# Sample scores: the rotary part as one product of stacked high and low parts, the sample steps two parts later, and the sums of x in another order

### What is the reference?

```
def mla_attend(q_lat, q_rope, ckv, krope, q_pos, k_pos):
    s = einsum('bqhr,bkr->bhqk', q_lat, ckv) + einsum('bqhd,bkd->bhqk', q_rope, krope)
    s = s * MLA_SCALE                       # and a mask by chunks
    p = softmax(s, axis=-1)
    return einsum('bhqk,bkr->bqhr', p, ckv)
```

```
    m = sigmoid(ga) * y_a + sigmoid(gb) * y_b + sigmoid(gc) * y_c
```

### What does the change do?

The rotary product of the scores gets other operands. `kr4` and `q4` are fp32r tensors of 128 rows in four bands of 32: `kr4` holds the keys' high part, their low part, the high part again and the low part again; `q4` the queries' high part twice and their low part twice. One product over 128 rows gives the sum of the four partial products. ScalarE writes the high bands: two copies where there was one, for each half of the cached keys and for the new keys, and three copies for the queries (`queries_hi`). VectorE writes the low bands with two subtractions each: for the new keys (`new_lo`), the queries (`queries_lo`) and each half of the cached keys (`rope_lo`). The two memsets go, as no row is padding any more. The bank of transposed rotary keys is now given back by VectorE, after its subtractions, and no longer by ScalarE.

In `MA_STEPS` the transposes of rotary keys move one part forward, and the scores and all that follows them two parts back. The due times of the sums of x and of their high and low parts get tables of their own, `SUMS_AT` and `BLOCKS_AT`.

```diff
-MA_STEPS = {"keys0": 0, "keys1": 2, "rope_keys": 5, "scores0": 9, "probs0": 18, "scores1": 19, "values0": 21, "heads0": 23, "probs1": 28,
-            "values1": 30, "heads1": 32}
+MA_STEPS = {"keys0": 0, "keys1": 2, "rope_keys": 4, "scores0": 11, "probs0": 20, "scores1": 21, "values0": 23, "heads0": 25, "probs1": 30,
+            "values1": 32, "heads1": 34}
+SUMS_AT = (0.3, 1.8, 3.3, 7.5, 8.4, 9.3, 10.2, 11.1, 12.0, 12.9)
+BLOCKS_AT = (14.6, 17.0, 18.5, 20.5)
...
             if i == 0:
                 other("ACT", end + MA_DUE["keys_out"] + MA_DUE["new_keys"], "new_keys")
+                other("DVE", end + MA_DUE["keys_out"] + MA_DUE["new_lo"], "new_lo")
+                other("ACT", end + MA_DUE["queries_hi"], "queries_hi")
+                other("DVE", end + MA_DUE["queries_lo"], "queries_lo")
         elif step == "rope_keys":
             other("ACT", end + MA_DUE["rope_out"], "rope_out")
+            other("DVE", end + MA_DUE["rope_lo"], "rope_lo")
...
     for j in range(GATE_SUMS):
-        other("DVE", MA_DUE["block_sum"] + 1.5 * j, "block_sum", j)
+        other("DVE", SUMS_AT[j], "block_sum", j)
     for j in range(4):
-        other("ACT", MA_DUE["block_hi"] + 1.2 * j, "block_hi", j)
-        other("DVE", MA_DUE["block_lo"] + 1.2 * j, "block_lo", j)
+        other("ACT", BLOCKS_AT[j], "block_hi", j)
+        other("DVE", BLOCKS_AT[j] + MA_DUE["block_lo"], "block_lo", j)
...
-                pe.matmul(g[:, 0:n], qrs[:, e * P:(e + 1) * P], krTs[:, ks], start=False, stop=True).then_inc(*inc("group_ready"))
+                pe.matmul(g[:, 0:n], q4[:, e * P:(e + 1) * P], kr4[:, ks], start=False, stop=True).then_inc(*inc("group_ready"))
...
                 for h in range(2):
                     act.wait_ge(*group_ready(f"crT{h}", l))
-                    act.wait_ge(*at("s_fill", l, 3))
-                    copy(krTs[64:96, 512 * h:512 * h + 512], gbank(f"crT{h}")[0:ROPE, :]).then_inc(*group_free(f"crT{h}"))
+                    act.wait_ge(*at("s_fill", l, 1))
+                    copy(kr4[0:32, 512 * h:512 * h + 512], gbank(f"crT{h}")[0:ROPE, :])
+                    copy(kr4[64:96, 512 * h:512 * h + 512], gbank(f"crT{h}")[0:ROPE, :]).then_inc(*inc("c_new"))
+
+            def queries_hi():
+                act.wait_ge(*at("ql_rope", l, 8))
+                for r in (0, 32, 64):
+                    ins = copy(q4[r:r + 32, :], qrs[64:96, :])
+                ins.then_inc(*inc("c_new"))
...
-            dve.memset(qrs[:, :], 0.0).then_inc(*inc("s_fill"))
...
-            dve.memset(krTs[:, :], 0.0).then_inc(*inc("s_fill"))
...
+                elif step == "new_lo":
+                    dve.wait_ge(*at("c_new", l, 3))
+                    for r in (32, 96):
+                        ins = tt(kr4[r:r + 32, PAST:PAST + NS], krT[64:96, NP:T], f32(kr4[64:96, PAST:PAST + NS]), ALU.subtract)
+                    ins.then_inc(*inc("s_fill"))
+                elif step == "queries_lo":
+                    dve.wait_ge(*at("c_new", l, 4))
+                    for r in (96, 64):
+                        ins = tt(q4[r:r + 32, :], qrs[64:96, :], f32(q4[64:96, :]), ALU.subtract)
+                    ins.then_inc(*inc("s_fill"))
+                elif step == "rope_lo":
+                    for h in range(2):
+                        cols = slice(512 * h, 512 * h + 512)
+                        dve.wait_ge(*at("c_new", l, 5 + h))
+                        for r in (32, 96):
+                            ins = tt(kr4[r:r + 32, cols], gbank(f"crT{h}")[0:ROPE, :], f32(kr4[0:32, cols]), ALU.subtract)
+                        ins.then_inc(*group_free(f"crT{h}"))
```

More of the change, by code:

```diff
@@ L198, in unit_ma @@
     return MA_UNITS[n - U_MA]
-MA_STEPS = {"keys0": 0, "keys1": 2, "rope_keys": 5, "scores0": 9, "probs0": 18, "scores1": 19, "values0": 21, "heads0": 23, "probs1": 28,
-            "values1": 30, "heads1": 32}
-MA_DUE = {"keys_out": 0.6, "new_keys": 0.5, "rope_out": 0.8, "scores_out": 1.0, "exp": 4.8, "max": 3.6, "norm": 6.6, "fill": 1.0, "probs_out": 0.8,
+MA_STEPS = {"keys0": 0, "keys1": 2, "rope_keys": 4, "scores0": 11, "probs0": 20, "scores1": 21, "values0": 23, "heads0": 25, "probs1": 30,
+            "values1": 32, "heads1": 34}
+SUMS_AT = (0.3, 1.8, 3.3, 7.5, 8.4, 9.3, 10.2, 11.1, 12.0, 12.9)
+BLOCKS_AT = (14.6, 17.0, 18.5, 20.5)
+MA_DUE = {"keys_out": 0.6, "new_keys": 0.5, "new_lo": 1.2, "queries_hi": 3.2, "queries_lo": 4.2,
+          "rope_out": 0.8, "rope_lo": 1.7, "scores_out": 1.0, "exp": 4.8, "max": 3.6, "norm": 6.6, "fill": 1.0, "probs_out": 0.8,
           "values_out": 0.5, "heads_out": 1.2, "ya_hi0": 2.0, "ya_lo0": 3.4, "ya_hi1": 5.0, "ya_lo1": 6.4,
           "tanh": 0.3, "lo": 1.5, "merge": 0.3, "m_hi": 2.4, "m_lo": 3.6,
-          "block_sum": 0.3, "block_hi": 13.0, "block_lo": 14.4, "weight_hi": 0.3, "weight_lo": 1.5, "keep": 0.1, "last": 0.2, "pair_tanh": 3.0}
+          "block_lo": 1.4, "weight_hi": 0.3, "weight_lo": 1.5, "keep": 0.1, "last": 0.2, "pair_tanh": 3.0}
 KEPT = (0, 2, 3, 4)
@@ L442, in program @@
     uvr = at_off("uvr", 122496, [P, 2, HEADS * DV])
-    ckvT, krTs = at_off("ckvT", 51712, [P, 2, PAST + NS]), at_off("krTs", 60160, [P, PAST + NS])
+    ckvT, kr4 = at_off("ckvT", 51712, [P, 2, PAST + NS]), at_off("kr4", 60160, [P, PAST + NS], F32R)
+    q4 = at_off("q4", 119424, [P, HEADS * NS], F32R)
     ps = at_off("ps", 64384, [P, PAST + P])
@@ L491, in program @@
         "a_max": 32, "a_bias": 32, "a_inv": 32, "a_prob": 32,
-        "c_load": 32, "c_new": 3, "s_fill": 3, "s_fill2": 1, "s_max": 2, "s_bias": 2, "s_exp": 2, "s_inv": 2, "s_prob": 2,
+        "c_load": 32, "c_new": 6, "s_fill": 3, "s_fill2": 1, "s_max": 2, "s_bias": 2, "s_exp": 2, "s_inv": 2, "s_prob": 2,
         "ya_hi": 2, "ya_lo": 2, "mrg_t": 8, "mrg_m": 8, "m_hi": 8, "m_lo": 8,
@@ L1420, in sample_scores @@
                 pe.wait_ge(*group_freed("ql3", layer))
-                pe.wait_ge(*at("ql_rope", layer, 8))
+                pe.wait_ge(*at("s_fill", layer, 3))
                 pe.wait_ge(*group_freed("crT1", layer))
@@ L2673, in _ @@
                         copy(ckvT[:, k, PAST:PAST + NS], ckvn[:, k, NP:T]).then_inc(*inc("c_new"))
-                    act.wait_ge(*at("s_fill", l, 3))
-                    copy(krTs[64:96, PAST:PAST + NS], krT[64:96, NP:T]).then_inc(*inc("c_new"))
+                    copy(kr4[64:96, PAST:PAST + NS], krT[64:96, NP:T])
+                    copy(kr4[0:32, PAST:PAST + NS], krT[64:96, NP:T]).then_inc(*inc("c_new"))
+                elif step == "queries_hi":
+                    queries_hi()
                 elif step == "rope_out":
@@ L3665, in _ @@
                     tt(qp[64:96, j, :], qp[64:96, j, :], tmp[64:96, :], ALU.add).then_inc(*inc("q_turned"))
-                    if h == 0:
-                        dve.wait_ge(*at("s_fill", l, 1))
                     dve.wait_ge(*at("q_turned", l, h + 1))
@@ L3696, in sample_max @@
                     dve.wait_ge(*group_freed(f"ss{e}{c}", l))
-                dve.wait_ge(*(at("s_fill", l, 3) if e == 0 else at("s_fill2", l, 1)))
+                dve.wait_ge(*(at("s_fill", l, 1) if e == 0 else at("s_fill2", l, 1)))
                 dve.tensor_reduce(small[:, 56:57], ps[:, :], AX.X, ALU.max).then_inc(*inc("s_max"))
```

### What did one profiled run look like?

The page is one execution under the profiler, slowest core; times in us unless marked ns, Lnnn a source line. Parts: engine busy times, 40 slices in busy tenths (PEclk is TensorE's granted clock), DMA queues, the critical chain, the costliest instruction groups (busy, mean ns, idle before and its releaser), DMA issues.

```text
span 1945.4 us, 43326 instructions
## 1 busy us (share of the span) xinstructions
PE 1917.0 (99%) x17658; PEld 1831.5 (94%) x17658; DVE 1497.8 (77%) x2456; ACT 947.6 (49%) x1744; POOL 85.7 (4%) x99
## 2 busy tenths in 40 slices
PE   7999999999999999999999999999999999999998
PEld 6799998998999999999988999989989999999998
DVE  5698737777689998896778885487777899888774
ACT  5364235444544555564456522454455455556444
POOL 1000001000011000000110000010000200000101
PEclk9999999999999999999999999999999999999999
DMA  5243313221232233333423332132213332333331
GB/s 173 66 110 77 82 40 111 58 67 38 61 114 79 75 109 107 90 98 82 109 84 90 81 94 69 50 104 58 70 33 98 87 88 77 109 95 107 90 82 66
DMA packets 288275, 164.30 MB, mean 84 GB/s; under 512 B 9096, under 2 KB 279920, under 8 KB 288080
## 3 DMA queue, kind: packets, MB, share of 16 engines
q1 hardware_dynamic: 284048, 152.07, 28.4%
q0 software_dynamic: 3552, 8.36, 1.4%
q10 hardware_dynamic: 480, 1.13, 0.2%
HBM read 156.86 MB, written 4.66 MB: 83 GB/s over the span
## 4 chain that ended last, share of the span: by engine, by line
PE 94%; DVE 3%; ACT 1%; issue 1%; DMA 0%; DVEq 0%; ACTq 0%
PE acc L1083 37%; PE ring L1553 15%; PE acc L1069 8%; PE acc L1494 6%; PE ring L1103 5%; PE ring L1573 4%; PE acc L1553 4%; PE acc L1523 3%; PE ring L1377 2%; PE ring L1396 1%; DVE gsum L2891 1%; PE ring L1385 1%; PE ring L1447 1%; PE ring L1817 1%; DVE wlo L2891 1%
## 5 line engine op out<-in xcount | busy, mean ns | idle before, releaser
L2891 DVE TENSOR_TENSOR wlo<-raw,whi 128x512 fp32r<-128x512 f32 (+4 forms) x428 | 350.6, 826 | 158.7 <-ACT whi L1955 156.6
L1955 ACT ACTIVATE whi<-raw 128x512 fp32r<-128x512 f32 (+4 forms) x427 | 309.4, 734 | 293.3 <-PE acc L1083 209.6
L1083 PE MATMUL acc<-xh,whi 128*128 128x272 f32 x800 | 187.3, 315 | 3.1 <-DVE xl L2891 3.0
L1083 PE MATMUL acc<-xl,whi 128*128 128x272 f32 x800 | 165.5, 288 | 0.0
L1083 PE MATMUL acc<-xh,wlo 128*128 128x272 f32 x800 | 165.4, 288 | 0.0
L1553 PE MATMUL ring<-xb,whi 128*128 128x272 f32 x768 | 146.5, 288 | 2.2 <-ACT xf L1955 2.1
L1083 PEld LDWEIGHTS acc<-xh,whi 128*128 128x128 f32 x800 | 126.9, 189 | 18.6 <-issue 14.0
L1083 PEld LDWEIGHTS acc<-xh,wlo 128*128 128x128 f32 x800 | 126.0, 189 | 0.0
L1083 PEld LDWEIGHTS acc<-xl,whi 128*128 128x128 f32 x800 | 126.0, 189 | 0.0
L1553 PEld LDWEIGHTS ring<-xb,whi 128*128 128x128 f32 x768 | 120.4, 188 | 3.1 <-DVE wlo L2891 2.5
L1553 PE MATMUL ring<-xb,wlo 128*128 128x272 f32 x384 | 110.6, 288 | 0.0
(11 more groups left out here) (574 smaller groups left out, 5286.9 us busy)
## 6 DMA issues: line engine op xcount, KB each, us to landing
raw<-in_w_in_dram SPq DMA_DIRECT2D x104, 512.0 KB, 4.0
raw<-in_w_up_dram SPq DMA_DIRECT2D x88, 512.0 KB, 4.1
raw<-in_w_down_dram SPq DMA_DIRECT2D x32, 512.0 KB, 4.3
raw<-in_w_o_dram SPq DMA_DIRECT2D x16, 512.0 KB, 4.1
raw<-in_w_down_dram SPq DMA_DIRECT2D x16, 384.0 KB, 4.2
raw<-in_w_pc_dram SPq DMA_DIRECT2D x16, 256.0 KB, 2.8
raw<-in_w_pb_dram SPq DMA_DIRECT2D x16, 256.0 KB, 2.7
raw<-in_w_pa_dram SPq DMA_DIRECT2D x16, 256.0 KB, 2.8
```

What stands on the lines that cost most here:

```text
L1083: last = pe.matmul(dst[:, b * 512:b * 512 + HALF], w[:, c:c + P], x[:, k0 + a, b * HALF:(b + 1) * HALF], start=start and a == 0 and q == 0 ...
L1955: return act.activation(dst, src, ACT.Copy)
L2891: return dve.tensor_tensor(out, a, b, op)
```

### What were the times without the change?

| | |
|---|---|
| median of three runs | 1946.9 us (1946.86 to 1947.04) |
| the profiled execution | 1947.2 us |
| its span in the trace | 1945.4 us |
| TensorE busy | 1917.0 us, 99% of the span, 17,658 matmuls |
| VectorE busy | 1497.8 us, 77%, 2,456 instructions |
| ScalarE busy | 947.6 us, 49%, 1,744 instructions |
| GpSimd busy | 85.7 us, 4%, 99 instructions |
| mean granted clock of TensorE | 0.999 of full speed |

### What did the forecast say?

TensorE was taken to bound the kernel, its added waits rooted in VectorE's late sums; these outweighed shorter scores by 1.88 us a layer, +3.8 for two, on 1946.9 giving 1950.7, range 1948.6 to 1953.3.

### Did it help?

Change in run time: +0.27%.

The changed kernel takes 1952.33 us, the median of ten runs (1951.41 to 1954.06), against 1947.03 for the kernel before in ten runs (1946.86 to 1947.57). The ratio is 1.0027, with a 95% interval of 1.0018 to 1.0035: 5.3 us slower, a little over the 0.2% line in the middle, with that line inside the interval. The forecast was 1950.7, in a range of 1948.6 to 1953.3.

A forecast was written before the change was run, and what follows sets the result against it.

The forecast's parts named there:

- TensorE's saving: Rotary products in the scores become one record: each scores step 1.37 us shorter, 5.5 us over four if nothing waits.
- the two long waits: TensorE in merge A: 1.93 us before the second gate product for the tanh, 2.78 before the third for gs.
- The third wait: TensorE waits about 0.5 us before the first half's transposes, for VectorE's normalised probabilities.
- p2: Third gate product of the first pair; forecast to start at 480.19, after ScalarE's copy into gs.
- the clock drop: Rival, chance 0.15: waits before the second and third gate products lower TensorE's clock, 1.3 us a layer, 1953.3.
- the 0.61 us for 512 columns: Assumed VectorE time of one 512-column rotary subtraction; the four rotary subtractions were to cost 2.44 us.
- The 11.11 us of instructions: VectorE's 11 remaining sums and weight parts behind the rotary subtractions, the same in another order, 11.11 us.
- s2: VectorE's sum that ScalarE's next instruction waits for; forecast to end at 473.99 against 470.66, 3.33 us later.
- p1: Second gate product of the first pair, waiting for the tanh; forecast to start at 475.84, where it stood before.
- The faster one: Rival, chance 0.10: sums early enough because subtractions cost less than half; at a tenth, 1.0 us a layer gained, 1944.9.
- Taken back: Rival, chance 0.15: later gate-product waits absorb 0.5 us a layer; +0.9 to 1.3 a layer, 1948.7 to 1949.5.
- the product doesn't get short: Rival, chance 0.05: fp32r with 128 rows still takes two records; +0.7 us a layer, 1952.1.

The follow-up runs named there:

- e3: The changed kernel with the first two gate products of each layer's first pair computed twice on TensorE, same result; 1951.59 us, ratio 1.0023.
- e2: The changed kernel's new rotary product, copies and subtractions with the old order tables of the kernel before; 1952.97 us, ratio 1.0028.
- e10: The changed kernel's four bands in the orders of e7, so it differs from e7 only by the fourth band with its subtractions; 1943.57 us, ratio 0.9983.
- e7: The changed kernel with three bands (low by low left out) and the orders of VectorE and ScalarE set anew; 1939.39 us, ratio 0.9962.
- e8: Control: the kernel before with its old fp32 product and memsets, only the orders set anew; 1944.10 us, ratio 0.9985.
- e9: e4 with the first gate product computed twice and the second three times on TensorE, filling the wait, same result; 1951.98 us, ratio 1.0025.
- e1: The kernel before with the changed kernel's three orders only, old rotary product and memsets kept; 1949.82 us, ratio 1.0014.
- e6: The changed kernel's four bands and steps of the sample, with VectorE's and ScalarE's orders set by other due times; 1943.02 us, ratio 0.9978.
- e4: The changed kernel with the tanh of the gate columns one place earlier on ScalarE, ahead of s2's high part; 1954.64 us, ratio 1.0038.
- e5: The changed kernel, orders kept, with three bands in place of four, so four subtractions a layer instead of eight; 1951.49 us, ratio 1.0022.

### Why the prediction held, step by step

**The mechanism was right.** TensorE's saving, the places and releasers of the two long waits, and VectorE's idle time before the subtractions (0.8 forecast, 0.55 measured) came as forecast. The third wait, 0.5 us for VectorE before the transposes, shows in e3 (0.46), not in the changed kernel, where p2 is still running by then. That the new orders aren't the root is shown by e2: with the old ones the product alone is as slow. That the subtractions are the root is shown best by e10 against e7, where the second subtraction of each low part is paid for with a wait of 1.86 us a layer.

**One of its own signs of being wrong came.** The prediction named a granted clock below 1.00 between 470 and 485, and the clock was at 0.50 from about 476.5 to 483.4. Without the clock the prediction held 1949.7 to 1951.7 for possible; e3, with the full clock, lies in that band at 1951.59, and the changed kernel at 1952.33 doesn't. It lies in the whole range because that range took the clock drop in. Of the 1.6 us by which the forecast was short, 0.9 stand in e3 as well and 0.7 are between e3 and the change.

**What was mis-sized: the 0.61 us for 512 columns, and a little the copies ahead of them.** The four rotary subtractions take 2.82 us until the next sum starts (459.61 to 462.43), 0.70 each and not 0.61. That one of their operands lies in TensorE's bank doesn't explain it: the two of e7 read the bank as well and stand 0.60 apart (two in 1.28 at 463.33, one is 0.68), and the two for the queries, which read no bank, took 0.43 each in place of 0.34. What differs is the rows written: in the change each subtraction writes another band than the one before it (rows 32 and 96 in turn, for the queries 96 and 64), in e7 both write rows 32 to 63. No run tests that apart, so the cause stays open. The subtractions start 0.14 later than forecast, as ScalarE's copies take 0.60 us each (four in 2.40) and not 0.53, and end 0.52 later, at 463.32 in the clock of the earlier trace rows in place of 462.80. The 11.11 us of instructions behind them and 0.08 for the end were right: s2 is done at 474.51, forecast 473.99. That 0.5 goes through the whole chain. p1 starts at 476.38 (forecast 475.84) and, in the profiled execution, p2 at 480.71 (480.19). The clean chain is that of e3, where the clock stays full. There p1, p2 and the transposes start at 476.38, 480.72 and 482.92, and the fourth product at 488.30, with 0.50 added to its times. The last was forecast at 487.60. So a layer costs 2.58 us and not 1.88, two of them 5.2 and not 3.8.

**The clock drop, which I held for a rival at 0.15, came on top.** In the profiled execution it keeps p2 going until 482.68, 0.73 us past the point at which the probabilities are ready (481.05 + 0.82 + 0.08), and stretches the transposes from 0.99 to 1.32 us (482.68 to 484.00); in the second layer it is longer, and the first group of scores runs at half clock too. The fourth product starts 0.97 us later than e3's in the first layer (489.27 against 488.30). Over all runs its price is smaller, 0.74 by the medians of the change and e3, and not settled. Whether the clock falls differs between executions: the mean clocks of the ten runs go from 0.995 to 0.998, though they hold the start of the run as well (e8's profile has 0.998, with 1.00 in both merges). The Trainium skill, "TensorE: Matmul & The Clock Gate", section "Why this matters for your kernels", has the rule that gaps between bursts of matmuls lower the clock. The runs agree for the waits of 2.05 us and more in merge A, and 2.7 us come back in e9 by filling the gap.

**The row from which I priced it was a weak one.** The earlier trace rows show a drop behind a wait of 3.02 us; the changed kernel's execution has a wait of 2.93 us in the same place and no drop.

**The rivals.** The faster one is out: the subtractions cost more than half, not less. "Taken back" is out, as e3's 2.6 us a layer arrive at the end (its profiled span is 1950.1, 4.7 over the earlier trace rows, with merge A 0.50 earlier to begin with). That the product doesn't get short is out; its price was summed too low, since without 2 x 0.63 us in the second scores it would have been 1.3 us a layer and not 0.7. What I did not see is that the orders cost 1.4 us a layer by themselves (e1), since the tanh holds the exponential; in the changed kernel VectorE is later than that.

### What carries over to other kernels?

A gain on the busiest engine that is paid for on its feeder is worth what the feeder's order leaves of it: here 5.5 us of TensorE's time became a loss of 5.3 with one order and, with half of the subtractions left out (and the product of low by low with them), a gain of 7.8 with another (4.2 with all of them, e6), of which 3.1 were to be had without the product. So price a change of product and of order apart, with the old product in an order of its own as control. And where an engine has to wait in any case, a few microseconds of harmless matmuls in the gap can be cheaper than the gap.

### What did the runs show of the hardware?

More matmuls made the kernel faster: e9 does 9.4 us more of TensorE's work than e4 and takes 2.7 us less, with the granted clock at 1.00 in place of 0.50 behind the wait. In the merges of these profiles the clock fell behind waits of 5.31 us (e4), 2.58 (e5), 2.49 (the change, about 1 us into p1 and so before its wait of 2.15), 2.05 (e2) and, in one layer of the two, 1.86 (e10); it did not behind 1.77 (e6), 1.57 (e5), 1.45 (e1), or 0.99 and 1.07 (e3). A subtraction of 32 partitions by 512 columns took 0.68 us with an operand in TensorE's bank, as long as 128 partitions take (0.68 to 0.69 for the 128x512 weight parts): fewer partitions saved nothing.
